# Grouping the 64-row and the 128-row products of a recurrence chunk on TensorE

### Which function is being tuned?

```python
def step(S, inp):
    r_t, w_t, k_t, v_t, kk_t, a_t = inp
    sa = jnp.einsum('bhvk,bhk->bhv', S, -kk_t)
    S = (S * w_t[:, :, None, :] + sa[..., None] * (kk_t * a_t)[:, :, None, :]
         + v_t[..., None] * k_t[:, :, None, :])
    return S, jnp.einsum('bhvk,bhk->bhv', S, r_t)
...
S_fin, y = lax.scan(step, S0.astype(f32), (tm(r), tm(decay), tm(k), tm(v), tm(kk), tm(a)))
```

### What was edited?

In `pe_r` a head's two products (64 rows over the state, then 128 rows over the tokens) were issued one behind the other, head by head. Now a first loop issues the 64-row products of all heads and a second loop the 128-row ones. In `pe_y` the head's three products (128, 128, 64 rows) become a loop over the 64-row ones and then a loop over the pairs of 128-row ones. The accumulation now stays open over a whole bank, so the start flag is given only with the first product of a bank (and half of its partitions), and the group check is skipped. Shapes, operands, waits and signals stay.

```diff
@@ pe_r
         for h in range(NH):
+            u, f = h % 2, h // 2
+            r = slice(u * DH, u * DH + DH)
+            nc.tensor.matmul(self.state_bank[u][0:T, f * DH:f * DH + DH], self.ar[r, c.side, f, 0:T], self.s_mid[r, f],
+                             start=f == 0, stop=False, skip_group_check=True)
+        for h in range(NH):
             u, f, hs = h % 2, h // 2, slice(h * DH, h * DH + DH)
-            r = slice(u * DH, u * DH + DH)
-            out = self.state_bank[u][0:T, f * DH:f * DH + DH]
-            nc.tensor.matmul(out, self.ar[r, c.side, f, 0:T], self.s_mid[r, f], start=True, stop=False)
-            mm = nc.tensor.matmul(out, self.nkg[0:T, c.side, u, f, 0:T], self.vt[0:T, c.side, hs], start=False, stop=True)
+            mm = nc.tensor.matmul(self.state_bank[u][0:T, f * DH:f * DH + DH], self.nkg[0:T, c.side, u, f, 0:T],
+                                  self.vt[0:T, c.side, hs], start=False, stop=True, skip_group_check=True)
         mm.then_inc(self.r_mm, 1)
@@ pe_y
+        out = lambda h: self.state_bank[1][h % 2 * DH:h % 2 * DH + DH, h // 2 * w:h // 2 * w + w]
+        for h in range(NH):
+            u, f = h % 2, h // 2
+            r = slice(u * DH, u * DH + DH)
+            nc.tensor.matmul(out(h), self.s_mid[r, f], self.ry[r, f, 0:w], start=f == 0, stop=False, skip_group_check=True)
         for h in range(NH):
             u, f, hs = h % 2, h // 2, slice(h * DH, h * DH + DH)
-            r = slice(u * DH, u * DH + DH)
-            out = self.state_bank[1][r, f * w:f * w + w]
-            nc.tensor.matmul(out, self.us[0:T, hs], self.nty[0:T, u, f, 0:w], start=True, stop=False)
-            nc.tensor.matmul(out, self.vt[0:T, c.side, hs], self.nky[0:T, u, f, 0:w], start=False, stop=False)
-            mm = nc.tensor.matmul(out, self.s_mid[r, f], self.ry[r, f, 0:w], start=False, stop=True)
+            nc.tensor.matmul(out(h), self.us[0:T, hs], self.nty[0:T, u, f, 0:w], start=False, stop=False, skip_group_check=True)
+            mm = nc.tensor.matmul(out(h), self.vt[0:T, c.side, hs], self.nky[0:T, u, f, 0:w], start=False, stop=True, skip_group_check=True)
         mm.then_inc(self.y_mm, 1)
```

### What does the profiler show before the change?

How to read it: one execution, slowest core, us unless ns; L and a number is a source line. 1 busy time by engine, 2 the same in 40 slices (tenths; PEclk the granted TensorE clock), 3 DMA queues, 4 the chain that set the end, 5 groups by cost and what they waited for, 6 DMA issues and landing times. The chain is left out here.

```text
span 1114.9 us, 16955 instructions; the slowest of 8 cores (1088.4 to 1114.9 us)
## 1 busy us (share of the span) xinstructions
PE 968.5 (87%) x7294; PEld 848.0 (76%) x7294; DVE 626.4 (56%) x759; ACT 259.0 (23%) x394; POOL 278.5 (25%) x211
## 2 busy tenths in 40 slices
PE   1999999999999977789974899998989986778987
PEld 1999999999999967689973578786877764445544
DVE  6544454445534567475774455363543408969997
ACT  3211111011111122122432121120201106345553
POOL 0423323242234325300351000002200303313442
PEclk9999999999999998889995587685956958979999
DMA  7232333323332223133204100002200309967981
GB/s 228 63 97 87 95 96 95 88 69 109 95 93 83 91 76 103 47 131 111 68 1 127 62 1 6 1 11 66 71 6 2 105 5 293 330 206 260 319 314 47
DMA packets 34914, 115.96 MB, mean 104 GB/s; under 512 B 5768, under 2 KB 6664, under 8 KB 34840
## 3 DMA queue, kind: packets, MB, share of 16 engines
q1 hardware_dynamic: 31624, 105.40, 29.5%
q0 software_dynamic: 3072, 9.44, 2.9%
q10 hardware_dynamic: 144, 0.04, 0.0%
HBM read 113.99 MB, written 0.87 MB: 103 GB/s over the span
## 5 line engine op out<-in xcount | busy, mean ns | idle before, releaser
L242 PE MATMUL ring_f<-f_nh,wide_hi_f 128*128 128x260 f32 x704 | 199.7, 284 | 9.3 <-DVE f_nl L313 7.9
L244 PE MATMUL ring_f<-f_nh,wide_lo_f 128*128 128x260 f32 x704 | 199.5, 283 | 0.0
L243 PE MATMUL ring_f<-f_nl,wide_hi_f 128*128 128x260 f32 x704 | 198.9, 283 | 0.0
L228 DVE CAST wide_hi_f<-wide_raw 128x1024 fp32r<-128x1024 f32 (+1 forms) x68 | 47.2, 695 | 192.9 <-PE ring_f L244 192.9
L242 PEld LDWEIGHTS ring_f<-f_nh,wide_hi_f 128*128 128x128 f32 x704 | 133.2, 189 | 10.2 <-issue 8.6
L243 PEld LDWEIGHTS ring_f<-f_nl,wide_hi_f 128*128 128x128 f32 x704 | 133.1, 189 | 0.0
L244 PEld LDWEIGHTS ring_f<-f_nh,wide_lo_f 128*128 128x128 f32 x704 | 133.1, 189 | 0.0
L230 DVE TENSOR_TENSOR wide_lo_f<-wide_raw,wide_hi_f 128x1024 fp32r<-128x1024 f32 (+1 forms) x68 | 127.6, 1877 | 2.3
L242 PE MATMUL ring_f<-f_hh,wide_hi_f 128*128 128x260 f32 x352 | 99.7, 283 | 1.1 <-POOL f_hl L446 1.1
L243 PE MATMUL ring_f<-f_hl,wide_hi_f 128*128 128x260 f32 x352 | 99.3, 282 | 0.0
L244 PE MATMUL ring_f<-f_hh,wide_lo_f 128*128 128x260 f32 x352 | 99.3, 282 | 0.0
(11 more groups left out here) (348 smaller groups left out, 1965.5 us busy)
## 6 DMA issues: line engine op xcount, KB each, us to landing
wide_raw<-in_up SPq DMA_DIRECT2D x44, 512.0 KB, 3.8
stream_raw<-in_up SPq DMA_DIRECT2D x28, 512.0 KB, 6.4
wide_raw<-in_w_in SPq DMA_DIRECT2D x27, 512.0 KB, 3.8
stream_raw_early<-in_up SPq DMA_DIRECT2D x16, 512.0 KB, 5.0
wide_raw<-in_down SPq DMA_DIRECT2D x16, 448.0 KB, 3.3
stream_raw<-in_down SPq DMA_DIRECT2D x13, 512.0 KB, 5.1
stream_raw_early<-in_down SPq DMA_DIRECT2D x9, 512.0 KB, 5.2
wide_raw<-in_down SPq DMA_DIRECT2D x8, 512.0 KB, 3.6
```

What stands on the lines that cost most here:

```text
L228: self.nc.vector.tensor_copy(hi, raw).then_inc(self.rounded, 1)
L242: self.nc.tensor.matmul(out, wh, hi[:, k, c], start=k == 0, stop=False)
L243: self.nc.tensor.matmul(out, wh, lo[:, k, c], start=False, stop=False)
L244: return self.nc.tensor.matmul(out, wl, hi[:, k, c], start=False, stop=k == kn - 1)
```

### How long did it take before?

| | |
|---|---|
| time, median of 3 runs | 1118.24 us (1114.2 to 1124.0) |
| span of the profiled execution, slowest core | 1114.9 us (cores: 1088.4 to 1114.9) |
| its share of TensorE busy | 968.5 us, 87% |
| VectorE, ScalarE, GpSimd busy | 56%, 23%, 25% |
| mixing stage in the trace of the slowest core | about 612 to 918 us from the span's start |
| right-hand side, sample chunk, from its first product to the next step | 635.78 to 640.69 us |
| right-hand side, third prompt chunk | 829.16 to 838.72 us |
| outputs, sample chunk | 679.87 to 684.82 us |
| outputs, last chunk | 905.77 to 913.94 us |
| granted clock, 858 to 864 us; 894 to 900 us | 1.00; 0.50 of full speed |

### Faster or slower?

The edit saved 3.4% of the run time.

The changed kernel takes 1077.39 us (median of 4 runs, 1075.74 to 1080.63), the kernel before 1118.38 us (median of 4). The ratio is 0.9664, 95% interval 0.9632 to 0.9697: 3.4% faster, 37.6 us by the ratio and 41.0 us by the medians (the ratio leaves out one of the four executions, in which the cores of one half of the chip ran longer and at a lower clock). The forecast, 1100 us with a range of 1086 to 1109, had the direction and about half of the size.

The account below looks back on a forecast made before the run. TensorE was taken to bound the mixing stage. Savings of 10, 2.5, 2.9 and some 2 us sum to 17.4; with 2 us for clock gained and 1 us lost to VectorE waits, it predicted 1100 us, range 1086 to 1109.

Parts of the forecast that it names:

- TensorE limits the mixing stage, and a microsecond taken there arrives whole: Mixing stage, slowest core: TensorE busy 276.28 of 306.00 us, so time taken from it should pass almost whole to the end.
- new wait for VectorE: Some of the gain was expected to fall into waits for VectorE, costing another 1 us.
- A turn costs 0.19 us at 1.2 GHz: Switching between 64-row and 128-row products; 15 turns per chunk's right-hand side become one, saving 2.7 us at 1.2 GHz.
- The price of an unmixed product: Unmixed records: 0.21 to 0.22 us each in right-hand sides, about 0.11 in outputs, where 2.9 us were to be saved.
- The clock: A denser TensorE stream may keep the granted clock up a little longer, counted as 2 us.
- The way to the slower side: Eight 64-row products in a row hold 1.2 GHz through two 30 us stretches: about 1131 us; slower by over 1%: 0.04.
- forecast sum of 17.4 us: Right-hand sides: 10 us in four large chunks, 2.5 in the small; outputs: 2.9 us, some 2 for the small chunk.

### Why the direction was right and the size was wrong

The main cause of the 37.6 us (1118.38 to 1077.39 us, ratio 0.9664) is that TensorE no longer turns between 64-row and 128-row products some hundred times: with half of these turns left in (heads taken by pairs) the kernel took 1093.99 us. The gain has three parts: the turns themselves, the overlap of neighbouring products that they had prevented, and a clock that stays at 2.4 GHz for longer. Grouping the right-hand sides alone gave 1087.43 us (ratio 0.9751), the outputs alone 1107.73 us (0.9915); the product is 0.9668.

- **TensorE limits the mixing stage, and a microsecond taken there arrives whole: right.** The stage ended 36.5 us earlier in the profiled executions and the span was 36.3 us shorter; TensorE's idle time in it stayed (29.7 and 30.5 us). No new wait for VectorE appeared, for which the forecast had taken off 1 us.
- **A turn costs 0.19 us at 1.2 GHz: right, and shown.** With the old order kept and every product made 128 rows high, the pitch of a product in a large right-hand side fell from 0.62 to 0.42 us and the kernel took 1094.44 us. With turns halved (heads taken by pairs) a right-hand side took 6.78 us where 6.8 had been worked out, and the last outputs 4.00 us for 2.81, 0.20 us for each of 6 turns. The Trainium skill, "TensorEngine Tiling (Array Packing)", section "Key Properties", says that a change of tiling mode drains TensorE; the trace agrees with 0.19 us a turn.
- **The price of an unmixed product was the step that failed first.** The forecast took 0.22 us for a 64-row record, from a stream that stays in one half of the array, and 0.11 us for a record of the outputs. The second was a misreading: in the kernel before the state update issued four records every 0.21 us, 0.05 each:

```profile
914.20 0.43 PE L1433 MATMUL m_bank<-rw_vt,rw_kt 128*64 128x64 f32 x4
914.42 0.48 PE L1432 MATMUL m_bank<-rw_us,rw_bt 128*64 128x64 f32 x4
914.63 0.48 PE L1433 MATMUL m_bank<-rw_vt,rw_kt 128*64 128x64 f32 x4
```

In the changed kernel heads alternate between the two halves of the array with no turn in between, and neighbours run side by side: 0.13 us a record in the right-hand side of the third prompt chunk, 0.05 to 0.07 in the last outputs. With every 64-row product reading the lower half, the block of that chunk took 3.44 us instead of 2.15 and the kernel 1088.42 us. At a fixed 1.2 GHz a large right-hand side saved 4.0 us, 2.7 from turns and 1.3 from this, and the last outputs saved 5.4 us, 2.9 from turns and 2.5 from this, where 2.7 had been forecast for the one and 2.9 for the other.
- **The clock was the second: forecast as 2 us, some 10 found, in two ways.** By subtraction: with the four large right-hand sides counted at 1.2 GHz, the touched blocks save 4 x 4.0 + 2.2 (sample right-hand side) + 5.4 + 2.7 (sample outputs at 2.4 GHz, 8 x 0.53 less 1.52) = 26 us; the stage ended 36.5 earlier. By the clock: on the slowest core the stage's granted clock was 0.71 over 306 us and 0.78 over 270, that is about 177 and 119 us at 1.2 GHz. Of these 58 us some 26 were removed with the work; the other 32 are gone because more of the stage ran at 2.4 GHz. On the eight cores of the kernel before, which did the same work at different clocks, the stage took 292.5 to 303.8 us, 0.36 us more for each microsecond more at 1.2 GHz; by that 32 us are worth about 11. In the kernel before, the clock stood at 2.4 GHz when the second prompt chunk's right-hand side began, fell within about a microsecond, and the block took 9.5 us; after, it held, and the block took 3.3. That is the slowest core: after, the block ran at 2.4 GHz on five of the eight cores, before on none.
- **The way to the slower side did not come.** The 64-row products in a row did not hold the clock down: on the slowest core it stood at 1.00 through the right-hand sides of the first two prompt chunks, and the long stretches at 2.4 GHz stayed.

So the forecast sum of 17.4 us lacked about 5 us of side-by-side running in the four large right-hand sides, 2.5 in the last outputs, 1 in smaller items and 10 of clock, of which it had counted 2 beside the sum. That the thinner stream itself brings the clock down is likely but not fully shown. With the heads taken by pairs the kernel lost some 15 us against the changed one, 7 of them in the touched blocks; the rest goes with 28 us more at 1.2 GHz, seen on all of cores 0 to 5. With the 64-row products all on one half it lost 10 us by its slowest core, but only 4.8 in the mixing stage of cores 0 to 5, where the blocks cost 5.2: no loss of clock there. What decides when the clock falls stays open.

### What carries over to other kernels?

Look in a TensorE timeline for rows that alternate between tile heights with a pitch well above that of the same product in an unmixed block: regroup them so that all of one height come first, and within the low ones alternate the array's halves. Price the new stream from a block that has the same alternation of halves, not from one that stays in one half; and read a pitch as the distance of starts divided by the records in the row. If the granted clock falls inside the stretch, as it did here, a denser stream may be paid a second time by the clock (some 10 of 37 us here): give the range room on that side. Before you put a difference down to the clock, compare the same cores in both runs, and more than the slowest one.

### What did the runs show of the hardware that was not expected?

- TensorE counts as busy during turns: 2.00 of 2.00 us in the window from 762 us of the kernel before, with 7 records in it. The busy share did not show the loss; the number of records did.
- In the sample chunk, 8-row products mixed with 64-row ones and mixed with 128-row ones had the same pitch, 0.30 to 0.31 us at 1.2 GHz. In blocks, 8-row products took 0.22 us each (1.79 us for eight) and 64-row ones 0.12 (0.96 us for eight). This fits a turn between 8 rows and either height.
- The overlap reaches across a boundary between halves even when each half comes as a block of eight records: the block took 2.65 us, not the 3.44 of a single half.
